# A different sequence of the 32 experts: the eight largest moved from the third place of each four to the second

## The edit

The four base ranks of the iota that fills `seat` are put in another sequence, and the one place where the formula gives 31 (taken by expert 0) gets the rank that place 0 would have had.

```diff
-                for part, base in enumerate((16, 24, 0, 8)):
+                for part, base in enumerate((8, 0, 24, 16)):
                     bits = seat[:].rearrange("p (a b c d) -> p a b c d", a=2, b=2, c=2)[:, :, :, :, part]
                     nc.gpsimd.iota(bits, pattern=[[-1, 2], [2, 2], [4, 2]], base=base + 1, channel_multiplier=0,
                                    allow_small_or_imprecise_dtypes=True).then_inc(pk, 1)
                 pool.wait_ge(pk, 10)
                 nc.gpsimd.memset(seat[:, 0:1], float(E - 1)).then_inc(pk, 1)
-                nc.gpsimd.memset(seat[:, 13:14], 17.0).then_inc(pk, 1)
+                nc.gpsimd.memset(seat[:, 14:15], 9.0).then_inc(pk, 1)
```

## What the kernel has to compute

```python
logits = xf @ w_router + b_router                  # (320, 32)
top_val, top_idx = lax.top_k(logits, 4)
top_w = jax.nn.softmax(top_val, axis=-1)
...
gate = xb @ w_gate[e] + b_gate[e]                  # xb: the tokens of expert e
up = xb @ w_up[e] + b_up[e]
gate = jnp.minimum(gate, 7.0)
up = jnp.clip(up, -7.0, 7.0)
out = ((up + 1.0) * (gate * jax.nn.sigmoid(1.702 * gate))) @ w_down[e] + b_down[e]
...
y = jnp.zeros((N, D)).at[tok_sorted].add(rows * w_sorted[:, None])
x = x + g2 * y
```

## The kernel as it stood

| quantity | before |
|---|---|
| median time | 1786.86 us |
| profiled execution, its own time / its span | 1785.6 / 1783.9 us |
| busy: PE (TensorE) / DVE (VectorE) / ACT (ScalarE) | 1556.9 / 767.5 / 370.0 us |
| experts' stage | from about 797 us to 1768 us of the span |
| loads of one expert | 12 of 1,024 KB (12.58 MB) |
| DMA rate in most 15 us stretches of that stage | 423 to 428 GB/s |

### One profiled run, no edit

One profiled execution on the slowest core, in us unless ns is written; L12 is line 12 of the kernel. 1 busy time (PEld: TensorE's weight loads), 2 busy tenths in 40 slices (PEclk: granted clock), 3 DMA queues, 4 the chain that ended last, 5 costly groups with the idle time before them and its releaser, 6 DMA issues. The chain is left out here.

```text
span 1783.9 us, 27255 instructions
## 1 busy us (share of the span) xinstructions
PE 1556.9 (87%) x10155; PEld 889.7 (50%) x10156; DVE 767.5 (43%) x1545; ACT 370.0 (21%) x758; POOL 109.3 (6%) x199
## 2 busy tenths in 40 slices
PE   6998798899899999777998988979879989899795
PEld 4775585587466676573343343443433433434333
DVE  1455333244551002475345373473542643734626
ACT  3225112111141100222122121121221211212202
POOL 0211030120100600100000000000000000000000
PEclk8899999899899999887999999999989999999997
DMA  9453116412148343209999999999999999999991
GB/s 316 151 176 107 48 48 226 151 48 61 46 135 301 104 140 143 95 1 378 380 382 426 424 426 424 414 425 426 415 426 422 413 425 413 425 426 415 426 424 58
DMA packets 115090, 494.63 MB, mean 277 GB/s; under 512 B 9947, under 2 KB 27548, under 8 KB 65831
## 3 DMA queue, kind: packets, MB, share of 16 engines
q1 hardware_dynamic: 115034, 493.85, 69.4%
HBM read 487.39 MB, written 6.43 MB: 277 GB/s over the span
## 5 line engine op out<-in xcount | busy, mean ns | idle before, releaser
L766 PE MATMUL ps_mix<-hT,ring 128*128 128x320 f32 x896 | 260.3, 447 | 12.4 <-ACT cbuf L673 6.7
L766 PEld LDWEIGHTS ps_mix<-hT,ring 128*128 128x128 f32 x896 | 173.7, 197 | 91.3 <-issue 15.1
L1934 PE MATMUL ps_moe<-ring,hT_moe 128*64 128x512 f32 x672 | 151.2, 607 | 3.3 <-ACT hT_moe L1870 3.3
L1934 PE MATMUL ps_moe<-ext,xg 128*64 128x512 f32 x672 | 151.9, 610 | 0.4 <-DMA ext<-in_w_gate 0.4
L1934 PE MATMUL ps_moe<-ring,xg 128*64 128x512 f32 x672 | 147.1, 594 | 0.0
L2113 DVE TENSOR_SCALAR hid<-ps_moe 128x256 f32<-128x256 f32 (+1 forms) x96 | 48.8, 509 | 161.9 <-PE ps_moe L1880 112.6
L1911 PE MATMUL ps_moe<-ring,hT_moe 128*32 128x256 f32 x1216 | 83.4, 416 | 32.1 <-DMA ring<-in_w_down 25.9
L1911 PE MATMUL ps_moe<-ring,xg 128*32 128x256 f32 x1216 | 81.7, 417 | 24.5 <-DMA ring<-in_w_up 18.0
L1934 PEld LDWEIGHTS ps_moe<-ring,hT_moe 128*64 128x64 f32 x672 | 54.1, 140 | 92.7 <-issue 92.3
L2090 DVE TENSOR_TENSOR work<-work,ps_moe 128x640 f32<-128x640 f32 x128 | 99.2, 816 | 1.4 <-PE ps_moe L1950 0.3
L1934 PEld LDWEIGHTS ps_moe<-ext,xg 128*64 128x64 f32 x672 | 47.9, 141 | 94.2 <-issue 92.6
(11 more groups left out here) (409 smaller groups left out, 2144.4 us busy)
## 6 DMA issues: line engine op xcount, KB each, us to landing
ext<-in_w_gate SPq DMA_DIRECT2D x128, 1024.0 KB, 17.0
ring<-in_w_up SPq DMA_DIRECT2D x128, 1024.0 KB, 17.2
ring<-in_w_down SPq DMA_DIRECT2D x128, 1024.0 KB, 14.3
ring<-in_w_in SPq DMA_DIRECT2D x18, 2048.0 KB, 8.3
ring<-in_w_ada SPq DMA_DIRECT2D x12, 2048.0 KB, 10.9
ext<-in_state_gdn_rec SPq DMA_DIRECT2D x8, 512.0 KB, 7.0
out_rec_sample<-ext SPq DMA_DIRECT2D x8, 512.0 KB, 6.0
ring<-in_w_branch_b SPq DMA_DIRECT2D x2, 2048.0 KB, 8.7
```

The source lines that it names most:

```text
L766: last = nc.tensor.matmul(out, ring[:, place(i), k, P * j:P * j + P], rhs[:, k, :], start=k == 0, stop=k == NC - 1)
L1934: ends = [nc.tensor.matmul(ps[MID * a:MID * a + MID, bank + blk, :], lhs(blk, c), w[:, k, HALF * a:HALF * a + HALF], start=c == 0 and not ...
```

## A guess before measuring

The prediction took the experts' stage to be bound by its weight loads, 118.4 us a four. Its terms, -13.5 us at the end, +1.7 at the start and +4 for later fours, sum to -8 us: 1779 us, range 1774 to 1785.

## Measured

Faster: a run takes 0.79% less time than it did.

The changed kernel takes 1773.88 us (median of nine, 1766.39 to 1782.76); the kernel before, timed beside it, 1788.79 us (median of nine, 1782.72 to 1793.33). The ratio is 0.9921, 95% interval 0.9895 to 0.9947; by it the kernel is 14.1 us faster, interval 9.5 to 18.8 us. The span of the profiled execution went from 1783.9 to 1764.6 us; the one after is the fastest of its nine. Of these 19.3 us, 8.6 lie ahead of the experts' stage, where the change only writes other numbers into `seat`: the first load of the stage is issued at 805.34 us before and at 796.78 us after. From now on stage time means from that issue to the first step behind the last expert: 951.6 us before (805.34 to 1756.96) and 941.3 us after (796.78 to 1738.12). So 10.3 us were gained in the stage itself.

A forecast was written before the change was run, and what follows sets the result against it.

The forecast's parts named there:

- the tail: End of the experts' stage: two narrow experts behind the last two-block one let TensorE catch up, saving about 13.5 us.
- the start: Start of the experts' stage: one expert fewer loaded ahead of the first two-block one, so DMA loses 1.7 us more.
- the later fours: Middle of the experts' stage: one-block experts right before two-block ones, and one full four, cost an estimated 4 us more.
- An even gain over all eight fours: Experts' stage: narrow experts following each two-block one save 1.3 us in one four, evenly over eight; no chance given.
- The way to a slower time: Experts' stage: early two-block expert at reduced clock, each later four starves DMA 2 us more; near 1792 us; chance 0.05.

## Looking back

### Why the prediction was right

The prediction said 1779 us and 8 us faster; measured were 1773.88 us, at the lower edge of the stated range of 1774 to 1785 us, and a ratio of 0.9921, 14.1 us faster; the experts' stage of the profiled executions took 10.3 us less. The direction and the main term were right. Of the three terms the tail was a little large (-13.5 us, measured -11.5), the start too small (+1.7, measured +5.4), and the later fours had the wrong sign (+4, measured -4.1). The last error alone is as large as the whole forecast gain; that the sum still came near is in part luck, because the other two work against it. (The 32 experts run at places 0 to 31. The stage goes from the issue of its first load to the first step behind the last expert. A stall is time that the DMA loses because every buffer is full, and the tail is what TensorE still has to do when the loads are over. A narrow expert has up to 32 tokens, one of one block up to 64, a two-block one more; the eight two-block experts are the ones that moved from the third place of each four to the second. The clock, below, is TensorE's granted clock as a share of its full speed.)

**Main cause: the tail.** The prediction said that the loads bound the stage, so that the last two-block expert, at place 30 with one narrow one behind it, leaves work over when the last load has landed, and that with two narrow ones behind it TensorE has caught up. That is what happened: from the end of the loads to the step behind the last expert it is 16.0 us before and 4.5 us after, 11.5 us less. With the last four experts alone put back into the old sequence the tail was 16.5 us again, the stage took 951.7 us (941.3 us with the full change, 951.6 us before) and the kernel was at 1.0017 (0.9996 to 1.0037) of the time before. With the last four alone in the new sequence the tail fell to 3.8 us and the kernel took 0.9977 (0.9957 to 0.9996) of the time before; its stage gained only 5.7 us, because two of the two-block experts then stood closer together (4.8 us of stalls) and the first stall was 14 us long. So the tail carries the gain. The term was forecast as 13.5 us: it took the end of the loads from the bytes moved, but the 2.4 us behind it from TensorE's last wait, which ends about 2 us later than the bytes do.

**The start: mis-sized.** The prediction said that the DMA loses 1.7 us more there, because the first two-block expert starts with one expert fewer loaded ahead of it. It lost 14.6 us instead of 9.2 us, 5.4 us more. What was missing is a pause of TensorE just when every buffer is full: the narrow expert behind the first two-block one stood still for 3.89 us before its first matmul and ran the next ones slowly, and took 23.0 us. With places 1 and 2 exchanged in the changed kernel the narrow expert behind the two-block one took 19.7 us, 3.2 us less, the stall was 9.6 us and the stage 935.9 us, 5.4 us better than the change itself. In whole time that is not clear of the scatter: 0.9886 (0.9842 to 0.9931) of the time before, against 0.9921 (0.9895 to 0.9947) for the change. Nor does the start alone fix the stall: with the new sequence in the last four alone it was 14 us, although the first 28 places are as before; the first expert took 4.4 us longer there. Why TensorE pauses stays open: the narrow code ran in the loop for the first time there, but with the direction turned and the two-block experts left at the third place of each four it did so too, at place 3, without a pause.

**The later fours: wrong sign.** The prediction added 4 us, since experts of one block now stand right before the two-block ones and one four is full. The stalls behind the later two-block experts fell instead, from 5.8 to 1.7 us. The step that failed is that it looked only at how long the experts of a four take: it put the four with an expert of one block more at about 120 us of TensorE, near the 118.4 us of its loads, but the two-block expert and the two behind it there took 50.8, 25.9 and 17.7 us, the narrow one at its head waited for its loads, and no stall came behind them. The traces show another thing: in five of the seven later cases before, TensorE's granted clock had fallen when the two-block expert began, and the five stalls lay behind just these. Here are the 5 us ahead of the two-block experts at places 6, 10 and 14 of the kernel before (PE clock is the third number from the end):

```profile
965.00:970.00 5.00, 3.38 (x40) 1.60 (x42) 0.79 (x2) 0.14 (x1) 0.00 (x0) 1.00 1.01 424
1085.00:1090.00 5.00, 4.22 (x24) 1.83 (x26) 0.25 (x1) 0.28 (x1) 0.00 (x0) 0.51 1.02 429
1205.00:1210.00 5.00, 4.79 (x26) 2.01 (x28) 0.54 (x2) 0.85 (x4) 0.00 (x0) 0.50 1.01 426
```

Ahead of each, a small expert waits for its loads piece by piece. Behind the first of these three there was no stall, behind the two others 1.3 and 1.0 us (389 and 398 GB/s). In the changed kernel the clock was 1.00 at all seven, here ahead of places 5, 9 and 13:

```profile
932.00:937.00 5.00, 3.38 (x40) 1.60 (x42) 0.71 (x2) 0.22 (x1) 0.00 (x0) 1.00 1.01 424
1050.00:1055.00 5.00, 4.97 (x24) 1.39 (x20) 1.92 (x4) 0.00 (x0) 0.00 (x0) 1.00 1.01 426
1169.00:1174.00 5.00, 3.37 (x40) 1.50 (x34) 1.48 (x3) 0.41 (x2) 0.00 (x0) 1.00 1.01 428
```

Its two small stalls left (409 and 393 GB/s) stand behind two-block experts of 52.1 and 52.3 us, in whose middle the clock fell, to 0.62 and 0.57 in 5 us. With the same direction but the two-block experts left at the third place the clock ahead of six of the seven was 1.00, without a stall behind them; ahead of the last it was 0.66, and 2.5 us were lost there. With the new sequence in the last four alone the sequence ahead is that of before, narrow and one-block experts behind the two-block ones included; there too the stalls went with the clock: 0.66, 0.60 and 0.55 ahead of three, with 0.6, 1.1 and 1.5 us behind them, and 0.94 or 1.00 ahead of three others, with 0.2 us or nothing. So it is not simply that narrow experts now stand behind the two-block ones. A low clock did not always cost: in the changed kernel with the last four put back it was 0.54 ahead of the two-block expert at place 5, and with the first pair exchanged 0.66 ahead of the one at place 29, with no stall behind either. The Trainium skill, page "TensorE: Matmul & The Clock Gate", section "What's actually happening", gives 1.2 GHz as the state of an idle array and 2.4 GHz as that of a busy one. The rows show these two levels, 0.50 and 1.00, with 0.50 behind stretches of waits; but not every such stretch lowered it, as the rows at 965 us before and 932 us after show with 1.00. The link from clock to stall is read from traces; no run changed the clock alone, so it stays an inference.

**The rivals.** An even gain over all eight fours, the rival to the tail when the experiments were planned, fell: turning the direction, so that narrow experts follow each two-block one, but without the shift left the stage at 951.4 us and the kernel at 0.9988 (0.9961 to 1.0015). The way to a slower time that the prediction named, a first two-block expert at a reduced clock and a starved DMA in each later four, did not come about: that expert took 49.4 us, as before, and the later stalls fell.

**What stays open.** The measured 14.1 us and the 10.3 us of the stage differ by less than the interval (9.5 to 18.8 us). In the profiled execution after, the part ahead of the stage was 8.6 us shorter; in those of the four experiments it was 0.3 to 3.9 us shorter than before. No run looked for the cause of that scatter. The stage times, stalls and tails come from one profiled execution of each kernel.

### What to carry to other kernels

In a stage bound by streamed loads, the sequence of uneven items matters at its two ends: put light items last, so that the compute has no arrears when the last load lands (11.5 us here), and count a heavy item that comes while the buffers are still full from the start as lost loading (9 to 15 us here). In the middle this sequence was worth 4 us only, and its direction alone nothing in sum. Look in the trace for pauses of the compute while every buffer is full: the narrow expert that paused 3.89 us there took 3.2 us longer, and the DMA lost 5 us more, than with places 1 and 2 exchanged.

### What the runs showed of the hardware

A pause of TensorE that no wait explains: the narrow expert right behind a two-block one that came first in the loop stood still for 3.89 us in the changed kernel and 4.11 us in the one with its last four put back. It did not pause where a narrow expert had run in the loop before (places 1 and 2 exchanged), nor where one of one block had (the direction turned, the two-block experts left at the third place), though there too it was the first pass of the narrow code. Each view of the DMA over the two pauses has one packet of the instruction queue in it (39 packets and 0.64 MB in the whole execution, 16 KB each); but so has the view over the same step of the exchanged kernel, without a pause. The Trainium skill, page "Runtime: NRT & Kernel Launch", section "Instruction fetch mechanics", says that instructions are refilled in blocks of 16 KiB by a DMA queue of the sequencer's own and that a taken branch to code not yet there stalls until its page is fetched; the pauses would fit that, but no run here shows that they are such stalls. The section also speaks of a window of two pages, by which turns among branches further apart than that would fetch again each time, although it gives TensorE's memory 128 KiB. The trace shows no such fetching: beyond the first few experts (970 us before, 960 us after) the two instruction queues moved only 2 and 4 more packets to the end, while the three branches went on alternating.

TensorE's granted clock was 0.50 to 0.66 in the 5 us ahead of five of the later two-block experts of the kernel before, while a small expert waited for its loads, and 1.00 in other such stretches (965 to 970 us before, 932 to 937 us after).
